# Bidirectional gated DeltaNet head loop: scalings of k late in the head, the conv branch's first factor on VectorE, scan steps 2 to 7 one merge level sooner, the output norm moved

## What was changed

The scaling of k by beta (BEK) moves from merge levels 0 and 1 to levels 5 and 6, the one for the state (kd) to after w's copy. C is taken out of PSUM by VectorE instead of ScalarE, and the fills stand in the order C0, X0, C1, X1, H0, H1. Scan steps 2 to 7 each stand one merge level sooner. The norm's column sums stand between fill B1 and w's matmuls, and ScalarE's Ln and Exp ahead of its copy of w. The diff, cut:

```diff
-            for name in ("T", "C0", "C1", "H0", "X0", "X1", "H1", "H2", ...
+            for name in ("T", "C0", "X0", "C1", "X1", "H0", "H1", "H2", ...
...
-                return (f_dve if by[1][0] in "XDB" else f_act).at(by)
+                return (f_dve if by[1][0] in "CXDB" else f_act).at(by)
...
 # TensorE
             def solve(h):
...
                 fill(h, "B1")
+                if h > 0:
+                    out_norm(h - 1)
...
-                    fill(h, ("C1", "X1")[g])
+                    fill(h, ("X0", "X1")[g])
                     exponent(h, g, "a")
                     if h > 0:
                         scan_os(h - 1, g)
-                    fill(h, ("H0", "H1")[g])
-                    fill(h, ("X0", "H2")[g])
+                    if g == 0:
+                        fill(h, "C1")
+                    else:
+                        fill(h, "H0")
+                        fill(h, "H1")
                 merge_m(h, 0)
+                if h > 0:
+                    scan_v(h - 1, 2)
+                fill(h, "H2")
                 fill(h, "H3")
                 if h > 0:
+                    scan_os(h - 1, 2)
                     fill(h, "Z0")
                 for lv in range(1, 7):
                     merge_m(h, lv)
-                    if h > 0:
-                        scan_v(h - 1, lv + 1)
+                    if h > 0 and lv < 6:
+                        scan_v(h - 1, lv + 2)
...
-                    if h > 0:
-                        scan_os(h - 1, lv + 1)
+                    if h > 0 and lv < 6:
+                        scan_os(h - 1, lv + 2)
...
                 solve(h)
-                if h > 0:
-                    out_norm(h - 1)
...
 # ScalarE
                 for g in range(2):
                     exponent(h, g, "y")
-                    fill(h, ("C0", "H0")[g])
                     exponent(h, g, "a")
                     if h > 0:
                         scan(h - 1, g)
-                    if g == 0:
-                        fill(h, "C1")
-                    else:
-                        fill(h, "H1")
-                        fill(h, "H2")
+                fill(h, "H0")
+                fill(h, "H1")
                 for lv in range(1, 7):
                     if lv == 1:
+                        fill(h, "H2")
                         fill(h, "H3")
+                        if h > 0:
+                            scan(h - 1, 2)
...
                 u_out(h)
-                w_out(h)
                 if h > 0:
                     out_rs(h - 1)
+                w_out(h)
...
 # VectorE
+                if name[0] == "C":
+                    q.wait_ge(*(cv_dve.at((h - 1, "conv")) if h > 0 else pa_act.at((22, "silu"))))
+                    e.tensor_copy(out=scr[0][:, cols], in_=b).then_inc(*f_dve.up(key))
+                    return
...
+            def k_decayed(h, d):
+                e.tensor_tensor(out=kd[h % 2][d], in0=ktok, in1=colv(1, d * 8 + h), op=ALU.mult).then_inc(*tk_dve.up((h, d, "kd")))
...
                 merge_m(h, 0)
-                k_scaled(h, 0)
+                if h > 0:
+                    scan_v(h - 1, 2)
+                    scan_os(h - 1, 2)
                 for lv in range(1, 7):
                     merge_m(h, lv)
-                    if h > 0:
-                        scan_v(h - 1, lv + 1)
-                    if lv == 1:
-                        k_scaled(h, 1)
-                    elif lv == 2:
+                    if h > 0 and lv < 6:
+                        scan_v(h - 1, lv + 2)
+                    if lv == 2:
                         decays(h)
...
                         fill(h, "D")
-                    if h > 0:
-                        scan_os(h - 1, lv + 1)
+                        k_scaled(h, 0)
+                    elif lv == 6:
+                        k_scaled(h, 1)
+                    if h > 0 and lv < 6:
+                        scan_os(h - 1, lv + 2)
...
                 w_out(h)
+                for d in range(2):
+                    k_decayed(h, d)
                 if h > 0:
                     out_norm(h - 1)
```

More of the change, by code:

```diff
@@ L227, in build_nc @@
         for h in range(H):
-            for name in ("T", "C0", "C1", "H0", "X0", "X1", "H1", "H2", "H3", "Z0", "Z1", "G0", "G1", "A0", "D", "A1", "B0", "B1"):
+            for name in ("T", "C0", "X0", "C1", "X1", "H0", "H1", "H2", "H3", "Z0", "Z1", "G0", "G1", "A0", "D", "A1", "B0", "B1"):
                 if h > 0 or name[0] not in "ZG":
@@ L637, in merge_r, with out_norm @@
                     i.then_inc(*rt_mm.up((h, d, lv)))
+            def out_norm(h):
+                q.wait_ge(*ho_act.at((h, "sq")))
+                for half in range(2):
+                    i = e.matmul(bank(6 + half), lhsT=onesb, rhs=scrb[1][:, half * 512:(half + 1) * 512], start=True, stop=True)
+                i.then_inc(*ho_mm.up(h))
             def solve(h):
@@ L690, in scan_os @@
                 i.then_inc(*sc_o.up((h, n)))
[L692 to L696, removed]
             for h in range(H):
@@ L949, in fill @@
                 cols, tt = half_of(name[0] + str(int(name[1]) % 2))
[L950 to L953, removed]
+                if name[0] == "H":
                     d = int(name[1]) // 2
@@ L1052, in _ @@
                     merge_r(h, lv)
-                    if h > 0:
-                        scan(h - 1, lv + 1)
+                    if h > 0 and lv < 6:
+                        scan(h - 1, lv + 2)
                 if h > 0:
@@ L1248, in fill @@
                 cols = half_of(name)[0]
+                if name[0] == "C":
+                    q.wait_ge(*(cv_dve.at((h - 1, "conv")) if h > 0 else pa_act.at((22, "silu"))))
+                    e.tensor_copy(out=scr[0][:, cols], in_=b).then_inc(*f_dve.up(key))
+                    return
                 if name[0] == "X":
-                    q.wait_ge(*f_act.at((h, "C" + name[1])))
+                    q.wait_ge(*f_dve.at((h, "C" + name[1])))
                     e.tensor_tensor(out=scr[0][:, cols], in0=scr[0][:, cols], in1=b, op=ALU.mult).then_inc(*f_dve.up(key))
-                else:
-                    q.wait_ge(*cv_dve.at((h, "conv")))
-                    e.tensor_tensor(out=zc[:, h, cols], in0=scr[1][:, cols], in1=b, op=ALU.mult).then_inc(*f_dve.up(key))
+                    return
+                q.wait_ge(*cv_dve.at((h, "conv")))
+                e.tensor_tensor(out=zc[:, h, cols], in0=scr[1][:, cols], in1=b, op=ALU.mult).then_inc(*f_dve.up(key))
             def conv_taps(h, part):
@@ L1266, in k_scaled @@
             def k_scaled(h, d):
-                idx = d * 8 + h
                 q.wait_ge(*f_act.at((h, "T")))
@@ L1270, in k_scaled @@
                     q.wait_ge(*w_mm.at((h - 1, d)))
-                e.tensor_tensor(out=BEK[d], in0=ktok, in1=colv(0, idx), op=ALU.mult).then_inc(*tk_dve.up((h, d, "bek")))
-                e.tensor_tensor(out=kd[h % 2][d], in0=ktok, in1=colv(1, idx), op=ALU.mult).then_inc(*tk_dve.up((h, d, "kd")))
+                e.tensor_tensor(out=BEK[d], in0=ktok, in1=colv(0, d * 8 + h), op=ALU.mult).then_inc(*tk_dve.up((h, d, "bek")))
+            def k_decayed(h, d):
+                e.tensor_tensor(out=kd[h % 2][d], in0=ktok, in1=colv(1, d * 8 + h), op=ALU.mult).then_inc(*tk_dve.up((h, d, "kd")))
             def decays(h):
@@ L1399, in _ @@
                     if g:
-                        fill(h, "X0")
+                        fill(h, "C1")
                     y_and_a(h, g, "y")
@@ L1403, in _ @@
                         scan_v(h - 1, g)
-                    if g:
-                        fill(h, "X1")
+                    if not g:
+                        fill(h, "C0")
+                    fill(h, ("X0", "X1")[g])
                     y_and_a(h, g, "a")
```

## The computation

```python
y_a = (bg * _conv_rows(cg * xa, p['conv_w'], n_rows)) @ p['conv_out_w']
...
tmat = lower + jnp.eye(CHUNK, dtype=jnp.float32)
rhs = jnp.concatenate([v * beta[..., None], kb * jnp.exp(gc)[..., None]], axis=-1)
sol = lax.linalg.triangular_solve(tmat, rhs, left_side=True, lower=True, unit_diagonal=True)
u = sol[..., :dv]
w = sol[..., dv:]
...
k_dec = k * jnp.exp(gc[..., -1:] - gc)[..., None]
...
def step(s, inp):
    u_i, w_i, qd_i, kd_i, a_i, gl_i = inp
    v_new = u_i - jnp.einsum('bhck,bhkv->bhcv', w_i, s)
    o_i = jnp.einsum('bhck,bhkv->bhcv', qd_i, s) + jnp.einsum('bhcs,bhsv->bhcv', a_i, v_new)
    s = s * gl_i[..., None, None] + jnp.einsum('bhck,bhcv->bhkv', kd_i, v_new)
    return s, o_i
...
o = (o * lax.rsqrt(jnp.mean(o * o, axis=-1, keepdims=True) + EPS)
     * p['dn_norm_w'].astype(jnp.float32)
     * jax.nn.silu(z.astype(jnp.float32).reshape(b, t, DN_HEADS, DN_HEAD_DIM)))
```

## Baseline

| what | us |
| --- | --- |
| median of 3 runs | 1265.19 |
| the profiled execution's own time | 1268.44 |
| its span on the slowest core | 1266.9 |
| busy: TensorE / VectorE / ScalarE | 1073.1 / 619.2 / 504.7 |
| chain that ended last: TensorE / VectorE / ScalarE | 66% / 10% / 8% |
| one head: solve for u (L644) at 613.13 and again at 671.38 | 58.25 |
| TensorE idle before w's matmuls (L651) at 616.73, ended by VectorE's copy of u (L1313) | 0.77 |
| TensorE idle before merge level 0 (L615) at 640.12, ended by VectorE's L1294 | 1.26 |
| TensorE: scan step 2 (L672) starts, level 2's right product (L628) starts | 651.06, 653.07 |

### One profiled run, no edit

The page is one execution under the profiler, slowest core; times in us unless marked ns, Lnnn a source line. Parts: engine busy times, 40 slices in busy tenths (PEclk is TensorE's granted clock), DMA queues, the critical chain, the costliest instruction groups (busy, mean ns, idle before and its releaser), DMA issues.

```text
span 1266.9 us, 22705 instructions; the slowest of 8 cores (1258.1 to 1266.9 us)
## 1 busy us (share of the span) xinstructions
PE 1073.1 (85%) x8198; PEld 552.3 (44%) x8198; DVE 619.2 (49%) x1101; ACT 504.7 (40%) x727; POOL 419.6 (33%) x797
## 2 busy tenths in 40 slices
PE   1299939999989678787888888887889999999996
PEld 0144424444444335454554545463534444444442
DVE  4511101113478655778686868677746541111123
ACT  3321101113498836465555656564611351111111
POOL 5525875300031124242514142433342156540000
PEclk9599969999999888999999999999999999999998
DMA  9997999612172052433516060614297379870002
GB/s 195 156 137 98 148 151 154 91 21 84 50 101 35 1 71 17 73 42 67 76 31 92 15 94 15 90 26 64 39 151 190 51 101 154 117 112 1 1 34 100
DMA packets 116029, 102.76 MB, mean 81 GB/s; under 512 B 16208, under 2 KB 110672, under 8 KB 115920
## 3 DMA queue, kind: packets, MB, share of 16 engines
q0 software_dynamic: 100368, 79.94, 47.1%
q1 hardware_dynamic: 15552, 21.36, 5.0%
HBM read 168.57 MB, written 12.58 MB: 143 GB/s over the span
## 4 chain that ended last, share of the span: by engine, by line
PE 66%; DVE 10%; ACT 8%; issue 7%; DMA 5%; POOL 1%; SPq 1%; DVEq 0%; ACTq 0%; POOLq 0%
PE ps L397 24%; PE ps L439 12%; PE ps L570 10%; DMA t_ring<-w_gu 3%; PE ps L382 2%; PE ps L740 2%; DMA t_xT<-xT 2%; PE ps L786 2%; PE ps L636 2%; PE ps L628 1%; PE ps L599 1%; PE ps L596 1%; PE ps L467 1%; PE ps L617 1%; POOL t_ring L1479 1%
## 5 line engine op out<-in xcount | busy, mean ns | idle before, releaser
L397 PE MATMUL ps<-t_uT,t_ring 128*128 128x512 bf16 x1408 | 309.4, 383 | 12.8 <-DMA t_ring<-w_gu 12.3
L397 PEld LDWEIGHTS ps<-t_uT,t_ring 128*128 128x128 bf16 x1408 | 138.8, 99 | 181.8 <-issue 19.6
L570 PE MATMUL ps<-t_uT,t_ring 128*128 128x512 bf16 x736 | 181.1, 390 | 22.9 <-ACT t_xT L959 10.3
L1146 DVE TENSOR_TENSOR t_arena<-t_scrb,ps 128x1024 bf16<-128x1024 bf16 x38 | 46.4, 1221 | 228.2 <-PE ps L397 228.2
L439 PE MATMUL ps<-t_arena 128*128 128x512 bf16 x704 | 156.2, 379 | 0.0
L857 ACT ACTIVATE t_scrb<-ps 128x1024 bf16<-128x1024 f32 x38 | 38.9, 1024 | 250.5 <-PE ps L397 250.5
L1479 POOL DMA_DIRECT2D t_ring<-w_gu x176 | 94.2, 622 | 126.7 <-PE ps L397 54.6
L1515 POOL COPY t_arena<-t_cb 128x256 bf16<-128x256 bf16 x80 | 41.0, 539 | 267.8 <-PE ps L636 267.8
L804 ACT ACTIVATE t_scrb<-t_xT 128x512 bf16<-128x512 f32 x64 | 39.3, 627 | 182.2 <-DVE t_xT L1105 167.6
L570 PEld LDWEIGHTS ps<-t_uT,t_ring 128*128 128x128 bf16 x736 | 67.6, 99 | 99.8 <-issue 36.8
L439 PEld LDWEIGHTS ps<-t_arena 128*128 128x128 bf16 x704 | 68.9, 98 | 83.1
(11 more groups left out here) (219 smaller groups left out, 1638.3 us busy)
## 6 DMA issues: line engine op xcount, KB each, us to landing
t_ring<-w_gu POOLq DMA_DIRECT2D x176, 128.0 KB, 6.3
t_ring<-w_ada POOLq DMA_DIRECT2D x144, 128.0 KB, 7.7
t_arena<-w_down POOLq DMA_DIRECT2D x128, 88.0 KB, 6.5
t_ring<-w_cxab POOLq DMA_DIRECT2D x64, 128.0 KB, 8.1
t_ring<-w_qkv POOLq DMA_DIRECT2D x48, 128.0 KB, 5.8
t_xT<-xT SPq DMA_DIRECT2D x8, 512.0 KB, 19.8
x_s<-t_xT SPq DMA_DIRECT2D x8, 512.0 KB, 2.6
t_ring<-w_zg POOLq DMA_DIRECT2D x64, 64.0 KB, 4.7
```

The lines of the kernel that those rows point to most:

```text
L397: i = e.matmul(ps, lhsT=r[:, o:o + 128], rhs=uT[:, c, half * 512:(half + 1) * 512], start=(c == 0), stop=(c == 7))
L570: m_ = e.matmul(b, lhsT=r[:, part * 1024 + c * 128:part * 1024 + (c + 1) * 128], rhs=uT[:, c, cols], start=(c == 0), stop=(c == 7))
L1146: e.tensor_tensor(out=hT[:, ft, :], in0=scrb[ft % 2][:], in1=gu_pair(2 * ft + 1)[:], op=ALU.mult).then_inc(*hm.up((l, ft)))
```

## On the chip

The kernel now needs 0.72% less time.

| | before | after | ratio, 95% interval |
| --- | --- | --- | --- |
| median of the timed runs, us | 1264.88 | 1255.80 | 0.9928 (0.9909 to 0.9948) |
| span of the profiled execution, us | 1266.9 | 1253.3 | |

A forecast was written before the change was run, and what follows sets the result against it. TensorE was taken to set the pace in heads 1 to 7, every wait in the chain. 2.5 us less per head, seven times 17 us, about 1 in head 0, discounted for unseen waits: 1250 us, range 1239 to 1261.

The forecast's parts named there:

- The end of a head gives 0.3 us: End of each head: waits of 0.77 and 0.98 us go, a new 1.7 us wait comes; about 0.3 us gained.
- The new wait behind table load, Ln and Exp: Before the next head's k-k products: TensorE waits 1.7 us for PSUM that ScalarE's later copy of w frees.
- The convolution's fills and the exponents behind them give 2.7 us: Convolution stretch of each head: ScalarE waits of 1.00 and 1.27 us before fills three and four go; 2.7 us gained.
- The merge levels lose 0.5 us: Merge levels of each head: new 1.9 us wait, less the rest of 1.52 and level 1's mask waits; 0.5 us lost.
- the 1.52 us before scan step 2: Wait before scan step 2, with VectorE busy scaling k: most of its 1.52 us was to go.
- About 1 us in head 0: Head 0, apart from the seven heads: about 1 us gained.
- Nothing lost behind the heads: After the last head: the prediction's sum holds no term there, neither gain nor loss.
- The way it could end on the other side: Convolution's 2.27 us only moves to the y-hat wait before level 0, both new waits full: 1274 us; slower had 0.08.

## Looking back

### Why the prediction was right on direction, and where it erred

The main cause of the measured outcome: the change takes 2.92 us out of the stretch with the convolution's fills, in a head in the middle, and gives 2.77 back behind merge level 0, 2.2 of them by TensorE's clock. There it puts a scan step ahead of the fill Z0 (8 matmuls of z's projection), TensorE waits 0.82 and 1.62 us for that step, and its granted clock falls in each of seven heads, to 0.50 during Z0 in six of them, so that Z0 takes 3.62 us instead of 1.89. With useless matmuls in these two waits, and the scan step's products starting as late as in the changed kernel, it took 1241.21 us instead of 1255.80: a gain of 24 us, not 9.

The likeliest time was put at 1250 us, in a range of 1239 to 1261; 1255.80 was measured. That it lies inside is partly luck. The sum held 17 us for seven heads, which gave 5.58, and 1 us for head 0, which gave 4.65. By terms, as one head in the middle shows them:

- *The end of a head gives 0.3 us* (the waits at the copy of u and at scan step 0 go, a new one for w's PSUM comes). Right in size: 0.24. The new wait behind table load, Ln and Exp was put at 1.7 us and measured 1.28, so the three waits alone would have given 0.47, and the other rows of that stretch took 0.23 of it back; the close fit is in part chance.
- *The convolution's fills and the exponents behind them give 2.7 us.* Right: 2.92, with VectorE emptying C and no wait left at the third and fourth fill. The two waits were 2.27 of it; one short fill of 0.39 us only moved behind merge level 0.
- *The merge levels lose 0.5 us.* This is the step that failed: they lost 2.77. The waits in it were sized well: 1.9 was forecast at scan step 2's state product, and 1.62 was measured, behind 0.82 at the v product. With both waits filled with useless work, and the steps as late, this stretch took 31.68 us against 31.26 before the change: a loss of 0.42, as forecast. What the sum did not hold is what came with these waits besides their length: the stretch from level 0 to behind level 1 took 9.29 us, with the clock at 0.52 for 7.08 of them, instead of 7.07 at 1.00 with the waits filled. That is 2.2 us in this head, and 11.9 in seven heads, since in three of them the clock of the kernel with filled waits fell elsewhere.
- The same term also hid a loss in a gain. It set the new waits against the 1.52 us before scan step 2, which goes without moving the steps, once the scalings of k are moved. With scan steps 2 to 7 put back and the rest of the change kept, the kernel took 1224.64 us, and this stretch 28.76. The steps' new places thus cost 31.2 us: by the difference to the kernel with filled waits, 14.6 for the clock and 16.6 for the places themselves.
- *About 1 us in head 0.* Mis-sized: 4.65. The convolution's stretch of head 0 has the same fills and gave 3.22 (23.11 to 19.89 us); its merges, beside which no scan runs, gave 1.43, with TensorE's wait for VectorE before level 1's right product down from 2.28 us to 0.41, since the scalings of k no longer stand there. This made up for part of the miss.
- *Nothing lost behind the heads*, which the sum took for granted: 1.98 us were. The heads end sooner, but the output projection still waits for its weights, 1.84 us instead of 0.59, and its first 16 matmuls behind that wait took 5.30 us at a granted clock of 0.68, those of the same product before the change 3.61 at 1.00.
- The way it could end on the other side was a loss in the waits, at 1274 us (1.3 us more per head, which the prediction does not add up; its terms give 1.2 to 1.4). The scan steps alone, put one level sooner in the kernel before, did make it slower, 1278.06 us. So three of the four parts were worth 40.6 us (1224.64 against 1265.26 for the kernel before, run beside it), and the fourth took 31.2 of them back.

The length of fill Z0 goes with the granted clock: 3.62 us at 0.50, and 1.89 us at 1.00 once the waits are filled with work. By what rule the clock is granted, these runs do not show.

### What to carry to other kernels

A wait on TensorE is not priced by its length alone: look at the granted clock of the stretch behind it (here 0.52), and at the length of the same matmuls there and elsewhere (3.62 against 1.89 us). Before moving a serial step ahead of a dense block of matmuls, see which engine's list holds the step's other half; here v_new stood behind two masks of 2.35 us, and the dense block that could have filled the wait stood behind the step. Where waits cannot be avoided, work that asks for nothing, even useless work, can be worth more than it costs: here 21 useless matmuls per head bought 14.6 us. And where one change has several parts, ask of each what it adds to the others: here the kernel without the moved scan steps was 31.2 us faster than with them.

### What the hardware showed that was not expected

The clock fell without any long wait. In the head shown the granted clock was 1.00 through the wait of 1.26 us before level 0 and the one of 0.82 us behind it, and 0.52 over the next 7.08 us; no wait before the fall was longer than 1.28. Before the change the same 1.26 us came without the 0.82, and behind it the clock fell in one of seven heads.

The order of the work does not settle it alone. With the scan steps back at their old levels the waits around level 0 are 1.26 us and one of 0.73 to 0.94 before fill Z0. The clock fell there in three of seven heads (0.68, 0.68 and 0.72 over the 5.4 us from level 0 on), where the second wait was 0.81, 0.73 and 0.73 us, and held in the others (1.00), one of which had the longest, 0.94. With the waits filled, it fell in two heads behind the 1.26 us alone, to 0.51 and 0.61 during level 0's matmuls. What decides between the heads was not tried and stays open.
